# Output and gate projections by seven quarter products, with weight and token sums on VectorE

### What is the reference?

```python
for layer in range(2):
    u = rms_norm(h, norm_pre[layer])
    mix = attention_or_recurrence(u @ w_in)               # (512, 1024), already gated
    y = mix @ w_out[layer]                                # output projection, 512x1024 by 1024x1024
    h = h + rms_norm(y, norm_post[layer])
    gate = sigmoid(h @ ple_w_gate[layer])                 # gate projection, the same size
    h = h + (p[layer] @ ple_w_proj[layer]) * gate         # inner size 256
# second block: projections, convolution, attention and pooling, then the experts:
y = silu(xs @ w_gate[e]) * (xs @ w_up[e]) @ w_down[e]     # 16 experts, 403 MB of weights in all
```

### Which lines change?

The output and gate projections of both layers are split in 2x2 quarters: tokens early and late, inner size first and second half, output columns first and second half. With the quarters A of the rows and B of the weights the kernel forms seven products of 256 tokens by 512 columns with inner size 512 (each as two token tiles `t`, 4 matmuls a tile), where the plain way has eight:

- p1 = A11 B11, p2 = A12 B21, p3 = s4 B22, p4 = A22 t4, p5 = s1 t1, p6 = s2 t2, p7 = s3 t3.
- VectorE forms four sums of token quarters (s1 to s4, each 128x1024) and four of weight quarters (t1 to t4, each 128x2048) for each projection. Most are written over quarters that are no longer needed.
- Each product is drained from PSUM into rows in SBUF (`y`), by ScalarE for p1 and the gate's p4, by VectorE with an addition for the others. The mean square, the scaling and the addition to `H` now read those rows and not PSUM; sigmoid works on them in place.
- The order of the tail goes by products and no longer by tiles; early rows are whole after p3, late ones after p4 (output) or p7 (gate).
- Two of layer 0's weight sums stand before the last two heads' scaling in attention. Some weight loads move: layer 0's `f1` and `q1` wait for the end of its tail, the second block's first slab `hy` for the end of layer 1's, and the slots of the expert ring's 8192 and 4096 offsets change places.

```diff
+        y = [cut(32768, TT, D), cut(4096, TT, D)]
+        row_s1 = cut(43008, 4, 256)
+        row_t2, row_t4 = [[cut(at + more, 4, T) for at in (8192, 12288)] for more in (0, 2048)]
...
 
-        rec_slab("f1", 0, 32768, ("o0", 7))
-        rec_slab("q1", 0, 34816, ("o0", 7))
-        half_slabs(("i1",), wr, (4096, 8192), (("out", 0, 3, 1),) * 2, 2 * D)
+        half_slabs(("i1",), wr, (4096, 8192), (("out", 0, 4, 1), ("gate", 0, 5, 1)), 2 * D)
+        rec_slab("f1", 0, 32768, TT)
+        rec_slab("q1", 0, 34816, TT)
         rec_slab("f1", 1, 4096, ("i1", 7, 1))
...
         slab(("count",), rows_of(a["inv_count"]), 2, T, 45584, ("u", 2, 3, 1))
...
             def tail(layer, follow, last_ready, middle=None):
-                def out_rows(i, last_ready=None):
-                    tile_rows(("out", layer), ("out", layer), mixT[layer], i, last_ready)
-
-                out_rows(0, last_ready)
-                out_rows(1)
-                for i in range(TT):
+                def product(tag, p, t):
+                    x = mixT[layer] if tag == "out" else hT2
+                    lo, hi = row_weights(tag, layer)
+                    t2, t4 = row_t2[layer], row_t4[layer]
+                    if p == 1:
+                        need_slab(pe, (tag, layer, 0))
+                        x, w = quarter(x, 0, 0, t), lo[:, 0:4, :]
+                    elif p == 2:
+                        x, w = quarter(x, 1, 0, t), lo[:, 4:8, :]
+                    elif p == 3:
+                        need_slab(pe, (tag, layer, 1))
+                        pe.wait_ge(*rows_added(tag, layer, 4))
+                        x, w = quarter(x, 1, 0, t), hi[:, 4:8, :]
+                    elif p == 4:
+                        pe.wait_ge(*weights_summed(tag, layer, 4))
+                        x, w = quarter(x, 1, 1, t), (t4 if tag == "gate" else lo[:, 4:8, :])
+                    elif p == 5:
+                        pe.wait_ge(*weights_summed(tag, layer, 1))
+                        pe.wait_ge(*rows_added(tag, layer, 1))
+                        x, w = row_s1[:, :, P * t:P * t + P], lo[:, 0:4, :]
+                    elif p == 6:
+                        pe.wait_ge(*weights_summed(tag, layer, 2))
+                        pe.wait_ge(*rows_added(tag, layer, 2))
+                        x, w = quarter(x, 0, 0, t), t2
+                    else:
+                        pe.wait_ge(*weights_summed(tag, layer, 3))
+                        pe.wait_ge(*rows_added(tag, layer, 3))
+                        x, w = quarter(x, 0, 1, t), hi[:, 0:4, :]
+                    row_product((tag, layer, p, t), x, w)
+
+                def pair(tag, p):
+                    product(tag, p, 0)
+                    product(tag, p, 1)
+
+                def turned(i):
                     pe.wait_ge(h_mixed, 4 * layer + i + 1)
                     tile_transposes(("h", layer), i, H[:, i, :])
-                    if i >= 2:
-                        pre(layer + 1, i - 2, u_rows[i % 2])
-                    else:
-                        out_rows(i + 2)
-                    tile_done(("h", layer), i)
-                    tile_rows(("gate", layer), ("gate", layer), hT2, i)
+
+                def ple(i):
                     pe.wait_ge(pT_loaded, 16 * (layer + 1))
                     w = need_slab(pe, ("ple", layer))
                     for half in range(2):
                         token_major(("ple", layer, i, half), w, pT[layer], i, c=512 * half, kt=2)
-                    if i == 1 and middle is not None:
-                        middle()
+
+                pair("out", 1)
+                pe.wait_ge(*last_ready)
+                for p in (2, 6, 5, 3, 7):
+                    pair("out", p)
+                for i in range(2):
+                    turned(i)
+                    product("out", 4, i)
+                for i in range(2):
+                    tile_done(("h", layer), i)
+                    product("gate", 1, i)
+                for i in range(2):
+                    product("gate", 2, i)
+                    turned(2 + i)
+                for i in range(2):
+                    tile_done(("h", layer), 2 + i)
+                    product("gate", 4, i)
+                pair("gate", 6)
+                pair("gate", 5)
+                if middle is not None:
+                    middle()
+                pair("gate", 3)
+                ple(0)
+                ple(1)
+                pair("gate", 7)
+                for i in range(2):
+                    pre(layer + 1, i, u_rows[i])
+                    ple(2 + i)
                 if layer == 0:
                     follow()
                     return
...
+            def row_weight(tag, layer, n):
+                lo, hi = row_weights(tag, layer)
+                t2, t4 = row_t2[layer], row_t4[layer]
+                if n == 3:
+                    dve.wait_ge(slabs[(tag, layer, 1)][-1], 16)
+                    ins = dve.tensor_tensor(hi[:, 0:4, :], hi[:, 4:8, :], hi[:, 0:4, :], ALU.subtract)
+                elif n == 2:
+                    dve.wait_ge(slabs[(tag, layer, 0)][-1], 16)
+                    dve.wait_ge(*weights_summed(tag, layer, 3))
+                    if tag == "gate":
+                        dve.wait_ge(filled, nth(("out", layer, 6, 1)))
+                    elif layer == 0:
+                        dve.wait_ge(*drained(("k0", 3, "d")))
+                    else:
+                        dve.wait_ge(filled, nth(("g1", RH - 1)))
+                    ins = dve.tensor_tensor(t2, hi[:, 0:4, :], lo[:, 0:4, :], ALU.add)
+                elif n == 1:
+                    dve.wait_ge(filled, nth((tag, layer, 1, 1)))
+                    dve.wait_ge(*weights_summed(tag, layer, 2))
+                    ins = dve.tensor_tensor(lo[:, 0:4, :], hi[:, 4:8, :], t2, ALU.subtract)
+                else:
+                    if tag == "out":
+                        dve.wait_ge(filled, nth((tag, layer, 2, 1)))
+                    dve.wait_ge(*weights_summed(tag, layer, 2))
+                    ins = dve.tensor_tensor(t4 if tag == "gate" else lo[:, 4:8, :], lo[:, 4:8, :], t2, ALU.subtract)
+                ins.then_inc(w_summed, 1)
...
+            def tail(layer, xT, gain, mix_ready, middle=None, strips=False):
+                rows_, lo, hi = y[layer], slice(0, 512), slice(512, D)
+
+                def product(dst, name, more):
+                    dve.wait_ge(filled, nth(name))
+                    return dve.tensor_tensor(dst, led.bank(name)[:, :], more, ALU.add)
+
+                def token_sums(tag, x, ns):
+                    a11, a12, a21, a22 = x[:, 0:4, 0:256], x[:, 4:8, 0:256], x[:, 0:4, 256:512], x[:, 4:8, 256:512]
+                    for n in ns:
+                        if n == 1:
+                            ins = dve.tensor_tensor(row_s1, a21, a22, ALU.add)
+                        elif n == 3:
+                            dve.wait_ge(*rows_added(tag, layer, 1))
+                            ins = dve.tensor_tensor(a21, a11, a21, ALU.subtract)
+                        elif n == 2:
+                            dve.wait_ge(*rows_added(tag, layer, 3))
+                            dve.wait_ge(filled, nth((tag, layer, 1, 1)))
+                            ins = dve.tensor_tensor(a11, row_s1, a11, ALU.subtract)
+                        else:
+                            dve.wait_ge(*rows_added(tag, layer, 2))
+                            dve.wait_ge(filled, nth((tag, layer, 2, 1)))
+                            ins = dve.tensor_tensor(a12, a12, a11, ALU.subtract)
+                        ins.then_inc(rows_summed, 1)
+
+                def out_product(p, t):
+                    early, late = rows_[:, t, :], rows_[:, 2 + t, :]
+                    name = ("out", layer, p, t)
+                    if p == 2:
+                        dve.wait_ge(*drained(("out", layer, 1, t)))
+                        product(early[:, lo], name, early[:, hi]).then_inc(by_dve, 1)
+                    elif p == 6:
+                        product(late[:, lo], name, early[:, hi]).then_inc(by_dve, 1)
+                    elif p == 5:
+                        dve.wait_ge(*drained(("out", layer, 6, t)))
+                        product(late[:, hi], name, late[:, lo]).then_inc(by_dve, 1)
+                    elif p == 3:
+                        dve.wait_ge(*drained(("out", layer, 5, t)))
+                        product(early[:, hi], name, late[:, hi]).then_inc(by_dve, 1)
+                    elif p == 7:
+                        dve.wait_ge(*drained(("out", layer, 3, t)))
+                        product(late[:, hi], name, late[:, hi])
+                        product(late[:, lo], name, late[:, lo]).then_inc(by_dve, 1)
+                    else:
+                        dve.wait_ge(*drained(("out", layer, 7, t)))
+                        product(late[:, lo], name, late[:, lo]).then_inc(by_dve, 1)
+
+                def gate_product(p, t):
+                    early, late = rows_[:, t, :], rows_[:, 2 + t, :]
```

(179 more changed lines are left out.)

138 lines of the change are left out of this document (73 added, 65 removed).

### Where does the old version spend its time?

How to read it: one execution, slowest core, us unless ns; L and a number is a source line. 1 busy time by engine, 2 the same in 40 slices (tenths; PEclk the granted TensorE clock), 3 DMA queues, 4 the chain that set the end, 5 groups by cost and what they waited for, 6 DMA issues and landing times.

```text
span 2110.3 us, 20503 instructions
## 1 busy us (share of the span) xinstructions
PE 1978.5 (94%) x8248; PEld 997.4 (47%) x8248; DVE 645.1 (31%) x1403; ACT 383.2 (18%) x782; POOL 265.6 (13%) x367
## 2 busy tenths in 40 slices
PE   8999999999999999999996998979898899979896
PEld 4688854444655544545543534324343434324333
DVE  2355542342898323143435101001020202001012
ACT  1033331114655111102311010100000010100002
POOL 3432100002687000001110000000000000000000
PEclk9999999999999999999997999999999999999998
DMA  9022240202111502412233799999999999999995
GB/s 267 3 61 60 81 150 0 80 11 89 60 41 64 190 1 100 122 39 69 91 120 159 316 426 429 425 428 429 427 428 427 427 427 427 427 429 426 428 427 213
DMA packets 100140, 486.59 MB, mean 231 GB/s; under 512 B 5855, under 2 KB 50234, under 8 KB 75984
## 3 DMA queue, kind: packets, MB, share of 16 engines
q1 hardware_dynamic: 97376, 480.79, 56.6%
q0 software_dynamic: 2384, 4.39, 0.7%
q10 hardware_dynamic: 288, 0.11, 0.0%
HBM read 483.13 MB, written 2.34 MB: 230 GB/s over the span
## 4 chain that ended last, share of the span: by engine, by line
PE 80%; DMA 12%; DVE 5%; ACT 2%; issue 1%; ACTq 0%; POOL 0%; POOLq 0%; DVEq 0%
PE bank L908 14%; PE bank L1412 13%; DMA arena<-in_w_up 12%; PE bank L900 12%; PE bank L1443 10%; PE bank L990 6%; PE bank L1363 3%; PE bank L1281 3%; PE bank L1389 2%; PE bank L930 2%; PE bank L1014 2%; PE bank L1433 2%; PE bank L1167 1%; PE bank L890 1%; PE bank L1236 1%; PE bank L1032 1%
## 5 line engine op out<-in xcount | busy, mean ns | idle before, releaser
L1412 PE MATMUL bank<-arena 128*64 128x512 f32 x2048 | 467.1, 614 | 68.7 <-DMA arena<-in_w_up 68.5
L1412 PEld LDWEIGHTS bank<-arena 128*64 128x64 f32 x2048 | 160.6, 142 | 372.2 <-issue 372.0
L908 PE MATMUL bank<-arena 128*128 128x512 f32 x704 | 306.6, 595 | 5.1 <-issue 4.3
L900 PE MATMUL bank<-arena 128*128 128x512 f32 x672 | 295.0, 597 | 0.0
L1443 PE MATMUL bank<-arena 128*64 128x512 f32 x960 | 218.7, 615 | 0.0
L908 PEld LDWEIGHTS bank<-arena 128*128 128x128 f32 x704 | 133.3, 191 | 169.2 <-issue 168.0
L900 PEld LDWEIGHTS bank<-arena 128*128 128x128 f32 x672 | 126.9, 191 | 154.6 <-issue 154.5
L2475 DVE TENSOR_TENSOR arena<-arena,bank 128x512 f32<-128x512 f32 x64 | 42.1, 685 | 408.7 <-PE bank L1389 408.1
L1498 ACT ACTIVATE arena<-bank 128x512 f32<-128x512 f32 (+3 forms) x130 | 70.4, 547 | 477.4 <-PE bank L908 147.0
L2490 DVE TENSOR_TENSOR arena<-bank,arena 64x512 f32<-64x512 f32 x64 | 44.5, 695 | 364.1 <-ACT arena L1737 362.5
L1737 ACT ACTIVATE arena<-bank 64x512 f32<-64x512 f32 x64 | 37.7, 589 | 551.4 <-PE bank L1412 509.4
(11 more groups left out here) (302 smaller groups left out, 1834.2 us busy)
## 6 DMA issues: line engine op xcount, KB each, us to landing
arena<-in_w_gate SPq DMA_DIRECT2D x64, 2048.0 KB, 23.7
arena<-in_w_up SPq DMA_DIRECT2D x64, 2048.0 KB, 27.1
arena<-in_w_down SPq DMA_DIRECT2D x60, 2048.0 KB, 23.2
arena<-in_att_w_in SPq DMA_DIRECT2D x24, 512.0 KB, 7.3
arena<-in_rec_w_in SPq DMA_DIRECT2D x12, 1024.0 KB, 5.7
arena<-in_ple_w_gate SPq DMA_DIRECT2D x4, 2048.0 KB, 11.6
arena<-in_w_down SPq DMA_DIRECT2D x8, 1024.0 KB, 16.7
arena<-in_w_in SPq DMA_DIRECT2D x6, 1024.0 KB, 8.3
```

The source lines that it names most:

```text
L900: mm = pe.matmul(bank[:, :], w[:, k, c:c + P], xT[:, k, :], start=(k == 0), stop=(k == KT - 1))
L908: mm = pe.matmul(bank[:, 0:n], xT[:, k, P * i:P * i + P], w[:, k, c:c + n], start=(k == 0), stop=(k == kt - 1))
L1412: mm = pe.matmul(banks[f][64 * part:64 * part + 64, :], xe[:, k, CAP * (e % 2):CAP * (e % 2) + CAP], w[:, kk, 512 * f:512 * f + 512], star ...
```

### How long did it take before?

| What | Before |
| --- | --- |
| Time, median of 3 | 2113.0 us |
| Profiled execution: its own time, its span | 2112.67 us, 2110.3 us |
| TensorE (PE) busy, matmuls | 1978.5 us, 94% of the span |
| VectorE (DVE) busy | 645.1 us, 31% |
| ScalarE (ACT) busy | 383.2 us, 18% |
| GpSimd (POOL) busy | 265.6 us, 13% |
| Mean granted clock of TensorE | 0.974 |
| Chain that ended last, by engine | PE 80%, DMA 12%, DVE 5%, ACT 2%, issue 1% |

### Faster or slower?

Change in run time: -1.5%.

| What | Before | After |
| --- | --- | --- |
| Time, median | 2113.0 us | 2083.7 us (four runs, 2079.8 to 2084.8) |
| Ratio to before | | 0.9852, 95% interval 0.9837 to 0.9868 |
| Profiled execution: its own time, its span | 2112.67 us, 2110.3 us | 2082.92 us, 2081.0 us |
| TensorE busy | 1978.5 us | 1950.1 us |
| VectorE busy | 645.1 us | 739.8 us |

The kernel became faster. The medians differ by 29.3 us; the ratio, which sets the kernels beside each other on the same chip, gives 31.3 us (26.2 to 34.4: from 0.9868 and 0.9837 of 2113.0), thus 2081.7 us.

The account below looks back on a forecast made before the run. TensorE was taken to set the time in both layers' tails, with the VectorE sums staying ahead. 2113.0 - 27.9 for matmuls + 2.5 for net waits = 2087.6 us; predicted 2087.5 us, between 2083 and 2096.

Parts of the forecast that it names:

- main mechanism: Output and gate projections of both layers' tails: 56 matmuls each for 64, at 0.87 us, saving 27.9 us over four projections.
- The waits: TensorE waits: about 3 us in layer 0, 1 in layer 1, 1 to 2 in attention; 2.5 us net of gaps.
- the four gaps of 1.1 us before the transposes: TensorE gaps before the transposes, 4.3 us in all, of which part should go.
- the third normalised tile: Layer 0: this tile is late, so one wait of about 3 us.
- The sums on VectorE: Projection sums: weight sums 36.5 us, token sums 19.5 us; they stay ahead, a product pair taking 7.0 us against 3.7.
- The strongest other side: Sums and row-statistics chains block TensorE throughout, none of 56.0 us hidden: 2141 us; slower was given chance 0.03.
- that distance: First row tile mixed about 40 us after the tail's start; TensorE comes for it at 42.
- The size of a weight sum: VectorE sum of 128x2048 priced at 2.28 us; sixteen of them make 36.5 us.
- The carry to the end: Expert weights stream at 414 GB/s until the end; that stretch should only start earlier, all 27.9 us lying on the path.

### Why was the prediction right in its main mechanism and missed a second one?

- **The main cause is the matmuls, as forecast.** Each output and gate projection has 56 matmuls in place of 64, and TensorE is busy almost without a break in both tails, so 32 matmuls at 0.87 us should give 27.9 us. Busy time fell by 28.4 us, and the two tails by 13.4 and 14.3 us. With one product of each projection formed twice, so that the old number of matmuls stood in the new kernel, the time went from 0.9852 to 0.9984 of that before: 27.9 us (21 to 34 by the ends of the intervals), all but 3.4 us of the whole gain (1 - 0.9984 of 2113.0). The tails of that kernel were 13.0 and 13.4 us longer than those of the kernel after.
- **The step that failed is the list of what the change moves.** The prediction had two kinds of terms, matmuls and waits, and nothing for the move of two exponent levels behind the states in the recurrence's first head. It is two lines of the whole diff, far from the tails. Done alone in the kernel before, it made that kernel 0.9975 as long (0.9965 to 0.9984), and the recurrence went from 236.9 to 233.1 us. A wait of TensorE for VectorE fell from 3.3 to 0.65 us (2.7 us), the low clock behind it went (1.5 us), a second stretch of low clock near 670 us was gone too (1.7 us; why is not known), and a new wait for ScalarE took 2.0 us back. The profile of before had announced it: TensorE's longest wait for VectorE in that stretch was this one.
- **The waits were priced 2 us too high.** The prediction took 2.5 us net: 3 us in layer 0's tail, 1 in layer 1's, 1 to 2 in attention, less part of the four gaps of 1.1 us before the transposes. Measured were 2.7 us (2.1 of it for the third normalised tile, as foreseen), 1.7 and 0.4 us, and all 4.3 us of the gaps were gone, a net of 0.5 us. With both corrections the sum is 2113.0 - 27.9 + 0.5 - 3.9 = 2081.7 us, as by the ratio. That it fits to a tenth is luck: the interval of the ratio is 2078.6 to 2085.1 us.
- **The sums on VectorE are hidden, as forecast.** With all sixteen weight sums and sixteen token sums cut to one column the tails took 168.38 and 136.41 us, and with them 168.37 and 136.40 us. The strongest other side, that none of their 56 us is hidden, was wrong by all of it within the tails; 0.4 us was paid in attention. It would not stay so with much more work: with each weight sum done twice, 36.5 us more, the kernel took 2102.9 us, and TensorE's transposes waited 2.6 and 5.6 us for mixed row tiles. The first such tile is ready 2 us before it is needed. The prediction had that distance right (40 against 42 us from the start of the tail; the trace has 39.3 and 41.4).
- **The size of a weight sum.** It takes 2.28 us for 128x2048 in float32, before and after. The Trainium skill, on its page "VectorE: DVE Perf Modes", section "The TRN2 errata", gives (N + 151)/0.96 ns for such an addition, 2.29 us for N = 2048; the trace agrees.
- **The carry to the end was right.** The experts' stretch is set by its weight stream at 414 GB/s and by TensorE, and it started 29 us earlier with the work before it. From the end of tail 1 the profiled executions took 1242.2 us before and 1240.1 us after. One piece of that is a stretch near 1077 us, where the kernel before had a granted clock of 0.57 for 4 us and the kernel after had none: 32 records of one line took 15.54 us there and 13.84 us after, 1.7 us. All three kept traces with the old tail have this fall, and of those with the new tail only the one with doubled sums; why it goes with the tail is open. The change's new places and loads are not the source: alone in the kernel before they made it 0.18% slower (interval 0.03 to 0.33%), 2.3 us of it a wait for a slab that is loaded later.
- **What stays open.** Why the clock of TensorE fell at one place in one execution and not in another: the falls near 670 and 1077 us are 1.7 us each. In the profiled execution of the kernel after one VectorE instruction took 6.03 us and not 0.68, and hid 3.3 us of the recurrence's gain; what held it is not known.

### What carries over to other kernels?

Where TensorE is busy without a break and VectorE idle for two thirds of the stretch, as here before the change, seven products for eight can return the removed matmuls nearly whole, provided that each sum is placed behind a drain that TensorE does not wait for; follow the chain up to the first normalised row, because that is where the slack was 2 us. Price every hunk of a diff, also the one-line moves far from its subject: here one was worth an eighth of the gain. When the gain is about 30 us, cut both traces at the same points of the work before believing a sum, since one odd instruction of 6 us or a fall of the clock hides or feigns a term.

### What did the runs show of the hardware?

The granted clock of TensorE fell to its lower level (1.2 of 2.4 GHz) behind rather short waits, and not each time. In the kernel before, behind a wait of 3.3 us at 541 us, it was 0.56 for 3.5 us. Near 670 us in the same execution it was 0.54 for 3.5 us behind waits of 0.37, 0.26 and 0.16 us; with the exponents' new order the same three waits stood there without a fall. In a repetition of the kernel after, TensorE waited 1.7 us, at 103.5 us, and then stood at the lower level for 10 us though it was busy throughout:

```profile
106.60:116.90 10.30, 10.30 (x23) 6.38 (x22) 5.15 (x23) 4.58 (x16) 2.11 (x2) 0.52 0.00 0
```

The same wait of 1.7 us stands in the profiles of before and after without such a fall, and tail 0 began at 305.45 us here and at 299.72 us there: 5.7 us between two executions of one kernel. The Trainium skill, page "TensorE: Matmul & The Clock Gate", section "Part 1: The HAM clock gate", says that an idle TensorE is set back to 1.2 GHz. The trace agrees for the wait of 3.3 us; that TensorE can stand at 1.2 GHz for 10 us, busy throughout, behind a wait of 1.7 us goes beyond it, and here the measurement decides.
